# Layer 0's differential attention: sample weights made in the step of their maximum, the low part of the heads behind the next weighted sum, the first key copy ahead of the heads' copy

### What does this kernel compute?

```python
def diff_attn_block(q, k, v, q_pos, k_pos, lam, rel_bias):
    s = jnp.einsum("bqhcd,bkhcd->bchqk", q, k).astype(F32) * (A_QK_DIM ** -0.5)
    bias = jnp.transpose(rel_bias[rel_bucket(k_pos[None, :] - q_pos[:, None])], (2, 0, 1))
    s = jnp.where(allowed, s + bias.astype(F32), NEG_INF)
    p = jax.nn.softmax(s, axis=-1)
    w = p[:, 0] - lam * p[:, 1]
    return jnp.einsum("bhqk,bkhd->bqhd", w.astype(v.dtype), v)
...
o_a = head_rms(o_a) * p["diff_subln"][e].astype(F32) * (1.0 - lam_init)
...
mixed = jnp.concatenate([o_a.reshape(bsz, t, A_V), o_b.reshape(bsz, t, B_V)], axis=-1)
x = x + mixed.astype(x.dtype) @ p["w_out_even"][e]
```

### Which lines change?

On VectorE a sample's weights (`past_weights`) are made one step of the loop earlier, at the end of the step in which its maximum was taken, and no longer between the key copy and the next maximum. On TensorE the last sample's fold goes ahead of the product with the values of the sample before it. On ScalarE the heads' copy of the last prompt tile goes behind the first key copy of the samples. In the head steps of the prompt, VectorE's low part of tile t - 2 goes from the end of step h = 1 to step h = 2, behind that step's weighted sum.

```diff
@@ TensorE
             for s in range(NB + 3):
-                if s >= 3:
+                if 3 <= s < NB + 2:
                     fold_w(s - 3)
...
                     out_steps(("out0", 0), t, 4 * i, 4 * i + 4)
+                if s == NB + 1:
+                    fold_w(NB - 1)
                 if s >= 3:
                     past_values(s - 3)
@@ ScalarE
             mixed_hi("mixA", TP - 2, 0)
-            head_copy(act, link, TP - 1)
             for s in range(NB + 3):
...
                     act_done.after("kTb", s)
+                if s == 0:
+                    head_copy(act, link, TP - 1)
@@ VectorE, prompt
                 dve.scalar_tensor_tensor(sA[:, n % 3, 0, 0:w], sA[:, n % 3, 1, 0:w], small[:, n % 3, 7:8], sA[:, n % 3, 0, 0:w], ALU.mult, ALU.add).then_inc(*dve_done.mark("w", t, h))
+                if h == 2 and t >= 2:
+                    mixed_lo("mixA", t - 2, 0)
                 if n + 2 < len(HEAD_STEPS):
                     maxima(n + 2, *HEAD_STEPS[n + 2])
                 if h == 1 and t:
                     sum_heads(("A", t - 1), T + t - 1, H, osqA)
-                if h == 1 and t >= 2:
-                    mixed_lo("mixA", t - 2, 0)
@@ VectorE, samples
                 if s == 0:
                     sum_heads(("A", TP - 1), T + TP - 1, H, osqA)
-                if 2 <= s < NB + 2:
-                    past_weights(s - 2)
...
                 if 1 <= s <= T:
                     mixed_lo("mixB", s - 1, 1)
+                if 1 <= s <= NB:
+                    past_weights(s - 1)
                 if s == 3:
                     a_tail(TP - 1)
```

### What did one profiled run look like?

How to read it: one execution, slowest core, us unless ns; L and a number is a source line. 1 busy time by engine, 2 the same in 40 slices (tenths; PEclk the granted TensorE clock), 3 DMA queues, 4 the chain that set the end, 5 groups by cost and what they waited for, 6 DMA issues and landing times. The chain is left out here.

```text
span 2044.9 us, 30005 instructions
## 1 busy us (share of the span) xinstructions
PE 1985.2 (97%) x11870; PEld 1723.1 (84%) x11870; DVE 1246.2 (61%) x2086; ACT 817.2 (40%) x1324; POOL 422.6 (21%) x590
## 2 busy tenths in 40 slices
PE   9999989999998999999999999999999899999998
PEld 7889767997788888989889888799877898988986
DVE  5453664435458867677853467643454977768784
ACT  4222552435354433333443446243534533424342
POOL 3012121000133313223110123210012322313311
PEclk9999999999999999999999999999999999999999
DMA  5324144235735546445321211623484464545441
GB/s 176 126 70 160 52 155 140 93 119 197 271 86 127 112 108 149 104 114 134 104 79 63 83 42 47 229 107 124 153 316 111 97 141 114 134 102 136 93 145 56
DMA packets 161052, 254.01 MB, mean 124 GB/s; under 512 B 9123, under 2 KB 99535, under 8 KB 160846
## 3 DMA queue, kind: packets, MB, share of 16 engines
q1 hardware_dynamic: 91234, 148.00, 21.3%
q0 software_dynamic: 69680, 104.08, 21.1%
HBM read 235.11 MB, written 18.24 MB: 124 GB/s over the span
## 5 line engine op out<-in xcount | busy, mean ns | idle before, releaser
L2329 DVE TENSOR_TENSOR w_lo<-raw,w_hi 128x1024 fp32r<-128x1024 f32 x177 | 212.9, 1217 | 234.4 <-ACT w_hi L1712 230.9
L897 PE MATMUL bank<-w_hi,hT_lo 128*128 128x512 f32 x720 | 290.4, 403 | 1.2 <-DVE hT_lo L2388 0.7
L899 PE MATMUL bank<-w_hi,hT_hi 128*128 128x512 f32 x720 | 281.7, 391 | 0.0
L898 PE MATMUL bank<-w_lo,hT_hi 128*128 128x512 f32 x720 | 281.1, 390 | 0.0
L897 PE MATMUL bank<-hT_hi,w_lo 128*128 128x320 f32 (+2 forms) x800 | 249.6, 312 | 5.4 <-DVE af L2866 4.6
L899 PE MATMUL bank<-hT_hi,w_hi 128*128 128x320 f32 (+2 forms) x800 | 247.5, 309 | 0.0
L898 PE MATMUL bank<-hT_lo,w_hi 128*128 128x320 f32 (+2 forms) x800 | 247.4, 309 | 0.0
L1712 ACT ACTIVATE w_hi<-raw 128x1024 fp32r<-128x1024 f32 x177 | 182.6, 1051 | 151.8 <-DMA raw<-w_ffn_down 76.8
L1709 ACT ACTIVATE w_hi<-raw 128x1024 fp32r<-128x1024 f32 x132 | 137.1, 1053 | 257.2 <-DMA raw<-w_ffn_up 132.1
L2321 DVE TENSOR_TENSOR w_lo<-raw,w_hi 128x1024 fp32r<-128x1024 f32 x132 | 160.0, 1218 | 68.5 <-ACT w_hi L1709 68.4
L2402 DVE TENSOR_TENSOR x<-x,bank 128x512 f32<-128x512 f32 x160 | 109.5, 684 | 131.0 <-PE bank L899 130.5
(11 more groups left out here) (440 smaller groups left out, 4158.7 us busy)
## 6 DMA issues: line engine op xcount, KB each, us to landing
raw<-w_ffn_gate SPq DMA_DIRECT2D x44, 512.0 KB, 5.2
raw<-w_ffn_up SPq DMA_DIRECT2D x44, 512.0 KB, 7.0
raw<-w_ffn_down SPq DMA_DIRECT2D x22, 1024.0 KB, 6.7
kcX<-cache_mem_k POOLq DMA_DIRECT2D x16, 1024.0 KB, 6.3
vcX<-cache_mem_v POOLq DMA_DIRECT2D x16, 1024.0 KB, 5.9
raw<-w_in_even SPq DMA_DIRECT2D x13, 1024.0 KB, 5.6
raw<-w_in_odd SPq DMA_DIRECT2D x12, 1024.0 KB, 5.1
sumN<-w_ffn_gate POOLq DMA_DIRECT2D x40, 256.0 KB, 4.1
```

The lines of the kernel that those rows point to most:

```text
L897: pe.matmul(out, wl, xh, start=first, stop=False)
L898: pe.matmul(out, wh, xl, start=False, stop=False)
L899: return pe.matmul(out, wh, xh, start=False, stop=last)
L2329: dve.tensor_tensor(w_lo[:, s, 0:n], raw[:, q % 2, UNIT * i:UNIT * i + n], flat(w_hi[:, s, 0:n]), ALU.subtract).then_inc(*lo_made.mark(c, u))
```

### How long did it take before?

| what | us |
|---|---|
| median of three executions | 2047.44 |
| profiled execution, device time | 2046.7 |
| its span | 2044.9 |
| TensorE busy in the span | 1985.2 |
| prompt's head steps, 222 to 278: TensorE busy of 56.00 | 52.38 |
| samples, 278 to 285: TensorE busy of 7.00 | 5.10 |
| samples, 285 to 290: TensorE busy of 5.00 | 4.03 |
| samples, 290 to 296: TensorE busy of 6.00 | 3.81 |
| samples, 296 to 302: TensorE busy of 6.00 | 5.68 |
| samples, 302 to 326: TensorE busy of 24.00 | 24.00 |

### What was expected?

The prediction took TensorE's short gaps as all there is to win, with VectorE's cycle setting the samples' pace up to s = 4. Gains of 2.3 + 0.4 + 0.7 = 3.4 us gave 2044.2 us, range 2041.4 to 2046.8.

### What happened to the run time?

Run time stayed within half a per cent, down by 0.33%.

The changed kernel takes 2040.89 us (median of 7 executions, 2039.81 to 2043.33), the kernel before 2047.58 us in the same comparison (7 executions, 2045.09 to 2049.22). The ratio is 0.9967 with a 95% interval of 0.9956 to 0.9978, a gain of 4.5 to 9.0 us. The profiled execution's span fell from 2044.9 to 2039.4 us, by 5.5.

A forecast was written before the change was run, and what follows sets the result against it.

The forecast's parts named there:

- Where it acts: Two stretches where TensorE is 97% busy: short gaps are all there is to win, 4.1, 3.2, 1.2 and 0.7 us.
- Prompt: Prompt's head steps: weighted sum ahead of the low part is ready in time; longest wait, 2.3 us, goes, two shorter stay.
- VectorE's cycle of some 5.2 us: Samples: the change reorders VectorE's items and removes none, so this cycle, setting the pace up to s = 4, stays.
- The scores of the samples' step 5: Samples: folds no longer wait, but key copy and maximum come later; these scores start about 0.4 us sooner, not 4 to 5.
- The heads' copy behind the first key copy: Samples' start: gives back 1.2 us, but delays the squares, their sum and the first maximum by 0.4 to 0.9 us.
- The last sample's fold ahead of the values before it: End of the samples: moving the last fold takes away TensorE's 0.7 us wait before the last values.
- The strongest way to be slower: Samples: split some 2 us later holds step 6's filling product, late key copies hold transposes; 6 us lost, 2051.5 us.

### Why was the prediction wrong?

The kernel became 6.7 us faster (2047.58 to 2040.89, interval 4.5 to 9.0), where 3.4 us and a range of 2041.4 to 2046.8 us had been forecast. The main cause is the moved low part in the prompt, and more than half of what it gives is TensorE's clock: with this move alone the kernel took 2044.86 us, and the stretch from the 14th head step to the end of the samples' loop shortened by 3.0 us, 1.09 of it by a shorter wait and 1.63 by a clock that no longer fell. The weights made a step sooner with the last fold ahead, alone, shortened it by 2.4 us. The heads' copy, moved alone, gave nothing (64.7 against 64.8 us). The whole change shortened the stretch by 4.9 us, from 64.8 to 59.9.

- Where it acts. The forecast named the short gaps of TensorE as all there is to win. This step failed: it counted idle time alone. In the kernel before, 2.33 us of idle time were followed by over 3 us at a granted clock of 0.50, 1.2 instead of 2.4 GHz, in which 3.43 us of work took 5.06. TensorE is 100% busy in those windows, so no row of waits shows this loss; the clock column does. With the gap filled by matmuls whose results nobody uses, the clock stayed at 1.00 and the same work took 3.41 us, at the same DMA traffic. The Trainium skill, in "TensorE: Matmul & The Clock Gate", Part 1, describes this as the engine's default: the clock is gated to half, and activity releases it. The traces agree in this: the clock fell behind idle times of 2.33 and 1.99 us and came back while TensorE worked.
- Prompt, forecast 2.3 us because the longest wait goes with the weighted sum ready in time: half right. The sum is ready in time (it ends about 0.5 us before TensorE is free), but the transposes also need a PSUM bank, the one that the moved low part drains, and stand 1.26 us for it; the forecast had left that out. So the wait gave 1.09 us instead of 2.3, and the clock, which was no term of the sum, gave 1.63. A rest of 0.2 came in the samples' first steps. That 2.3 us stand near the measured 3.0 is luck: one term was too large and one was left out.
- VectorE's cycle of some 5.2 us stays among the samples, as nothing is removed from its list: not quite. Between negated maxima it was 5.50, 5.15 and 5.51 us before and 4.98, 4.91 and 5.16 after, 1.1 us less in three steps. Two things make up 0.9 us of it. The weights now fill the 0.26 and 0.25 us in which VectorE stood for the high part of a split, and the product that makes them took 0.35 us in each of these steps; before, it took 0.53 and 0.60 us in two of them, where GpSimd was issuing a DMA for 0.44 and 0.51 us of that time. The Trainium skill, in "SBUF — State Buffer", "Who interferes with whom", says that a VectorE operation of this kind and GpSimd can contend for a shared port pair. The traces agree only in part: with the weights moved alone one such product of 0.35 us lies wholly inside the issue of a DMA, and no run isolated this, so this cause stays open.
- The scores of the samples' step 5, forecast 0.4 us sooner because key copy and maximum now come later: mis-sized. With the weights and the last fold alone they started 1.9 us sooner. Key copies did come later, by up to 0.9 us, but no maximum did: the first two came at the same time and the next three 0.5 to 1.1 us sooner. The price was real, but small: a key transpose waited 0.27 us for its copy and a filling product 0.36 us for a split, which cost 1.1 us from start to start. The forecast followed the steps by listed durations, and in VectorE's timeline the instruction behind a long one starts 0.06 to 0.09 us before that one's listed end; over a step of the kernel before, the listed times come to 0.3 to 0.4 us too much. How much of the miss that explains isn't shown.
- The heads' copy behind the first key copy, forecast to give back 1.2 us and to delay the first maximum by 0.4 to 0.9 us: the delay was 0.2 us. The copy moved alone started the first scores 0.9 us sooner, left the stretch as it was, and lengthened the idle time before the first fold from 1.42 to 1.99 us, with the clock at 0.50 behind it. Put back in the changed kernel it cost nothing (59.8 against 59.9 us).
- The last sample's fold ahead of the values before it, forecast 0.7 us: right in kind, worth 1.2. With it put back the wait of 0.67 us returned, and the stretch was 1.2 us longer.
- The strongest way to be slower, a late split and late key copies with 6 us lost: both waits came, with 0.36 and 0.27 us.

Open: 4.9 of the 5.5 us by which the spans differ lie in the stretch; the median's gain of 6.7 is 1.8 above it, though its interval of 4.5 to 9.0 holds 4.9. No trace shows a place for the 1.8. With 4.9 us alone the time would have been 2042.7 us, inside the range that had been forecast. The steps above explain why the stretch gained 4.9 and not 3.4 us; they don't explain that the median came out 0.5 us below the range. The kernel with the last fold back has the same riddle: its median is 4.0 us above the changed one, while its stretch is 1.2 us longer.

### What carries over to other kernels?

Read the granted clock behind every long idle time of TensorE, in windows of about 1 us: here a gap of 2.33 us cost another 1.63 us, in a stretch where the engine looks fully busy. A gap that can't be closed needs only to become shorter; here 1.26 instead of 2.33 us was enough.

Before you count a wait as gone, look at what else the waiting instruction needs, above all the bank that it opens. And when you follow a list of instructions, take the distance from start to start, not the sum of listed durations. The same holds for waits: here listed waits of 0.27, 0.36 and 0.67 us cost 0.5, 0.6 and 1.2.

An engine that is made to run ahead of its supplier only waits longer, and for TensorE a longer wait can bring the slow clock, as the one that grew from 1.42 to 1.99 us did here.

### What did the runs show of the hardware that was not expected?

- The clock falls on short idle times. It was 0.50 behind 2.33 to 2.35 us of idle time (in the kernel before and in the two that keep its order in the prompt and add no work) and behind 1.99 us, as it was behind the two long ones of 5.8 and 5.9 us later in the kernel, and stayed at 1.00 behind 1.42, 1.34, 1.26 and 1.15 us. What the engine did before the gap differs between these places too, so no rule is drawn from it.
- A matmul of 128x128 in f32 stands twice in the trace: 16 of them as 32, 3.73 us in all. The transposes of 128x128 in f32 stand once, four of them as four.
- Executions differ where nothing was changed. From the product that waits 5.9 us at about 1600 us to the last matmul it was 431.5 us in the trace of the kernel before, 432.9 in the changed one and 436.1 with the last fold back. Part of it is in TensorE's waits for `u2g` behind 1610 us, 1.1, 1.3 and 4.2 us in these three; why they differ isn't known.
